# A top-256 threshold search on VectorE: loop written out, candidate made directly from the decision

### Which function is being tuned?

```python
def block(args):
    qb, qib, wib, pb = args
    sc = indexer_scores(qib, wib, ki_all)
    sc = jnp.where(k_pos[None, None, :] <= pb[None, :, None], sc, -jnp.inf)
    _, idx = lax.top_k(sc, n_keep)          # n_keep = 256
    k_sel, v_sel = gather_kv(idx)
    return sparse_attend(qb, k_sel, v_sel, idx <= pb[None, :, None])
```

### Which lines change?

`cur`, `flip` and `bit` go. With `sel` the decision as 0 or 1, the candidate of round n+1 is `(sel << (31-n)) ^ ahead`, where `ahead` is the candidate of round n with bit 31-n and bit 30-n turned over; `ahead` needs no decision and is made while the counts are under way. The loop becomes 31 rounds in a row with constants for the bits. The decision's sign-extending shift pair goes, and the join moves behind the decision of the sample tile.

```diff
@@ -1167,7 +1167,7 @@
     v.one = m.small[:, 256:257]
     v.reln = m.small[:, 260:264]
     v.bound = m.small[:, 320:326]
-    v.cur, v.cand, v.flip, v.bit, v.sel = (m.ints[:, 8 * k:8 * k + 8] for k in range(5))
+    v.ahead, v.cand, v.sel = (m.ints[:, at:at + n] for at, n in ((0, 7), (8, 8), (32, 8)))
     v.ints7 = m.ints[:, 40:42]
     return v
 
@@ -1418,12 +1418,14 @@
     dve.tensor_scalar(m.rstd[:, 0:SEGW], v.iss, cand[:, 6:7], None, ALU.is_ge, ALU.add, accum_out=v.part[:, 0:1]).then_inc(s["dve_part"], 1)
     for i in range(2, ON_ACT):
         ch.go(dve.tensor_scalar(junk_at(m, i), mask_at(m, i), cand[:, i - 2:i - 1], None, ALU.is_lt, ALU.add, accum_out=v.cnt[:, i - 2:i - 1]))
-    ch.join()
+    if n:
+        following = 1 << (30 - n) if n < 31 else 0
+        ch.go(dve.tensor_scalar(v.ahead, v.cand[:, 0:7], (1 << (31 - n)) | following, None, ALU.bitwise_xor))
     dve.wait_ge(s["pe_cnt"], n + 1)
     ch.go(dve.tensor_scalar(v.sel[:, 6:7], m.ps[:, 0, 0:1], float(KEEP), None, ALU.is_ge))
+    ch.join()
     dve.wait_ge(s["act_cnt"], n + 1)
     ch(dve.tensor_tensor(v.sel[:, 0:6], v.cnt[:, 0:6], v.bound, ALU.is_le))
-    ch(dve.tensor_scalar(v.sel[:, 0:7], v.sel[:, 0:7], 31, 31, ALU.logical_shift_left, ALU.arith_shift_right))
 
 
 def last_tie(dve, ch, m, v, i):
@@ -1445,14 +1447,6 @@
 PENALTY = 3.4e38
 
 
-def decide_bit(dve, ch, m, s, v, n, bit, following):
-
-    ch.mark(dve.scalar_tensor_tensor(v.cand[:, 0:7], v.cur[:, 0:7], bit, v.flip[:, 0:7], ALU.bitwise_or, ALU.bitwise_xor), s["dve_cand"], n + 1)
-    ch.go(dve.tensor_scalar(following, bit, 1, None, ALU.logical_shift_right))
-    count_all(dve, ch, m, s, v, n)
-    ch(dve.scalar_tensor_tensor(v.cur[:, 0:7], v.sel[:, 0:7], bit, v.cur[:, 0:7], ALU.bitwise_and, ALU.bitwise_or))
-
-
 def vector_select(dve, ch, m, s, a, o):
     v, ps = index_views(m), m.ps
 
@@ -1460,19 +1454,18 @@
     for i in range(2, TT - 1):
         width = P * (i + 1)
         ch(dve.memset(v.bound[:, i - 2:i - 1], float(width - KEEP if i < ON_ACT else width - 2 * KEEP + 1)))
-    ch(dve.memset(v.bit, 1 << 30))
     ch.mark(dve.memset(v.cand, 0), s["dve_cand"], 1)
     count_all(dve, ch, m, s, v, 0)
-    ch(dve.tensor_scalar(v.cur[:, 0:7], v.sel[:, 0:7], -(1 << 31), None, ALU.bitwise_and))
-    ch(dve.tensor_scalar(v.flip[:, 0:7], v.sel[:, 0:7], 0x7FFFFFFF, -1, ALU.bitwise_and, ALU.bitwise_xor))
-    bits = v.bit[:, 0:1], v.bit[:, 1:2]
-    with dve.Fori(0, 15) as i:
-        start = ch.enter(i, 16)
-        for k in range(2):
-            decide_bit(dve, ch, m, s, v, i * 2 + (k + 1), bits[k], bits[1 - k])
-        ch.leave(start, 16, 15)
-    decide_bit(dve, ch, m, s, v, 31, bits[0], bits[1])
-    ch(dve.tensor_tensor(v.cand[:, 0:7], v.cur[:, 0:7], v.flip[:, 0:7], ALU.bitwise_xor))
+
+    ch(dve.tensor_scalar(v.ahead, v.sel[:, 0:7], -1.0, None, ALU.add))
+    ch.mark(dve.tensor_scalar(v.cand[:, 0:7], v.ahead, 1 << 30, None, ALU.bitwise_xor), s["dve_cand"], 2)
+    for n in range(1, ROUNDS):
+        count_all(dve, ch, m, s, v, n)
+        ins = dve.scalar_tensor_tensor(v.cand[:, 0:7], v.sel[:, 0:7], 31 - n, v.ahead, ALU.logical_shift_left, ALU.bitwise_xor)
+        if n < ROUNDS - 1:
+            ch.mark(ins, s["dve_cand"], n + 2)
+        else:
+            ch(ins)
     thr = v.cand.bitcast(F32)
     for i in range(ON_ACT, TT - 1):
         last_tie(dve, ch, m, v, i)
```

### Where does the old version spend its time?

The page is one execution under the profiler, slowest core; times in us unless marked ns, Lnnn a source line. Parts: engine busy times, 40 slices in busy tenths (PEclk is TensorE's granted clock), DMA queues, the critical chain, the costliest instruction groups (busy, mean ns, idle before and its releaser), DMA issues.

```text
span 2343.6 us, 27461 instructions
## 1 busy us (share of the span) xinstructions
PE 1735.7 (74%) x9013; PEld 898.1 (38%) x9014; DVE 1071.3 (46%) x2310; ACT 629.0 (27%) x976; POOL 244.4 (10%) x365
## 2 busy tenths in 40 slices
PE   3499996467765543996889759889952667798984
PEld 2264553355331111564556433333322333233333
DVE  2501224882828898763202343233345952233325
ACT  1301122003626642652210222111223141111112
POOL 0000000000130000003500011110030002111003
PEclk9699997668995555998889869999975777899996
DMA  5300001001157740007720067656650027776546
GB/s 214 152 0 2 6 4 29 11 6 26 36 154 262 267 179 0 2 1 251 279 87 1 2 219 244 238 203 228 206 175 26 4 76 255 275 240 252 171 149 224
DMA packets 128446, 302.24 MB, mean 129 GB/s; under 512 B 29245, under 2 KB 71737, under 8 KB 122185
## 3 DMA queue, kind: packets, MB, share of 16 engines
q1 hardware_dynamic: 86033, 148.29, 19.0%
q0 software_dynamic: 35392, 127.38, 15.8%
q10 hardware_dynamic: 6912, 25.17, 2.7%
HBM read 457.97 MB, written 40.20 MB: 213 GB/s over the span
## 4 chain that ended last, share of the span: by engine, by line
PE 38%; DVE 12%; DMA 8%; issue 4%; ACT 2%; POOL 1%; SPq 1%; POOLq 0%; DVEq 0%; ACTq 0%
PE ps L2047 12%; PE ps L2061 6%; PE ps L1759 5%; DMA arena<-in_w_up_dram 4%; DMA arena<-y_rows,slots 2%; PE ps L2032 2%; PE ps L1640 1%; PE ps L1989 1%; PE ps L1698 1%; PE ps L1650 1%; PE ps L1672 1%; DVE arena L2549 1%; DVE arena L1420 1%; DVE hT L564 1%; PE ps L1720 1%
## 5 line engine op out<-in xcount | busy, mean ns | idle before, releaser
L2047 PE MATMUL ps<-arena,hT 128*64 x768 | 357.7, 621 | 55.1 <-issue 25.7
L2048 PE MATMUL ps<-arena,hT 128*64 128x512 f32 x768 | 357.8, 621 | 0.0
L2287 DVE COPY arena<-arena 128x4096 f32 x48 | 110.4, 2301 | 299.4 <-PE ps L2048 260.6
L2047 PEld LDWEIGHTS ps<-arena,hT 128*64 128x64 f32 x768 | 105.5, 143 | 269.0 <-issue 269.0
L2061 PE MATMUL ps<-arena,hT 128*64 x384 | 175.0, 598 | 5.9 <-DVE arena L2295 5.9
L2062 PE MATMUL ps<-arena,hT 128*64 128x512 f32 x384 | 175.0, 598 | 0.0
L437 PE MATMUL ps<-arena,hT 128*128 128x512 f32 (+5 forms) x576 | 172.9, 462 | 1.2 <-ACT arena L522 1.2
L437 PEld LDWEIGHTS ps<-arena,hT 128*128 128x128 f32 (+1 forms) x576 | 93.6, 183 | 75.4 <-issue 70.4
L1759 PE MATMUL ps<-hT,arena 128*128 128x352 f32 x384 | 116.8, 468 | 0.6 <-DVE hT L1907 0.6
L1403 ACT ACTIVATE arena<-arena,ints 128x768 f32<-128x768 f32 (+2 forms) x96 | 99.1, 1033 | 59.0 <-DVE ints L1450 46.8
L2120 ACT ACTIVATE hT<-ps 128x256 f32<-128x256 f32 x48 | 18.4, 384 | 345.7 <-PE ps L2048 345.7
(11 more groups left out here) (473 smaller groups left out, 2937.7 us busy)
## 6 DMA issues: line engine op xcount, KB each, us to landing
arena<-in_w_gate_dram SPq DMA_DIRECT2D x48, 1024.0 KB
arena<-in_w_up_dram SPq DMA_DIRECT2D x48, 1024.0 KB
arena<-in_w_down_dram SPq DMA_DIRECT2D x48, 1024.0 KB
arena<-in_w_gate_dram POOLq DMA_DIRECT2D x48, 1024.0 KB
arena<-in_w_up_dram POOLq DMA_DIRECT2D x48, 1024.0 KB
arena<-in_w_down_dram POOLq DMA_DIRECT2D x48, 1024.0 KB
arena<-in_w_ada_dram SPq DMA_DIRECT2D x40, 1024.0 KB, 5.1
y_rows<-hT ACTq DMA_DIRECT2D x48, 512.0 KB, 2.8
```

Of the source, the lines that this page charges most:

```text
L2047: pe.matmul(ps[0:HP, 2 + k % 2, :], v.xt[:, k % 2, d, 0:HP], v.wa[:, bass.ds(slot + d * 512, 512)], start=(d == 0), stop=(d == DT - 1))
L2048: last = pe.matmul(ps[HP:P, 2 + k % 2, :], v.xt[:, k % 2, d, HP:P], v.wf[:, d * 512:d * 512 + 512], start=(d == 0), stop=(d == DT - 1))
L2287: mark(dve.tensor_copy(v.wf[:, 0:4096], v.wb[:, bass.ds(slot, 4096)]), s["dve_cg"], nth(i, k, 1) + base)
```

### How long did it take before?

| | before |
|---|---|
| median of 3 runs | 2351.11 us (2344.01 to 2352.9) |
| profiled execution, its own time | 2345.28 us |
| profiled execution, span | 2343.6 us |
| mean granted TensorE clock | 0.834 |
| PE busy | 1735.7 us (74%) |
| DVE busy | 1071.3 us (46%) |
| ACT busy | 629.0 us (27%) |
| search, first to last L1423 | 707.0 to 855.2 us |
| in 707 to 858 us: DVE busy | 132.98 us of 151.00 |
| in 707 to 858 us: ACT busy | 101.72 us |
| in 707 to 858 us: PE busy | 87.94 us, granted clock 0.56 |
| in 707 to 858 us: DMA share | 0.70, 250 GB/s |

### What was expected?

VectorE's serial chain was taken to set the search's pace. Savings of 13 + 7.1 - 1.6 - 1, with the rounds' edges about 18 us, gave 2333 us, range 2325 to 2342.

### What happened to the run time?

The edit saved 0.87% of the run time.

| | before | after |
|---|---|---|
| median of 11 runs each | 2347.35 us (2339.28 to 2354.36) | 2324.13 us (2319.72 to 2341.05) |
| ratio, 95% interval | | 0.9913 (0.9891 to 0.9936) |
| profiled execution, its own time | 2345.28 us | 2319.72 us |
| profiled execution, span | 2343.6 us | 2318.0 us |
| first to last start of the sample count (L1418) | 148.2 us | 125.7 us |

The account below looks back on a forecast made before the run.

Parts of the forecast that it names:

- VectorE's own chain sets the pace of the search: Search rounds: strictly serial, ScalarE idles 46.8 us waiting for the candidate; TensorE and the weight transfers have slack.
- Writing the loop out is worth 7.1 us: VectorE's search loop: writing it out takes away 15 turns, together 7.1 us of idle time.
- 0.42 us a round shorter: Decision to next count: three small instructions go, less 0.12 us for the join; net 0.42 us in 31 rounds, 13 us.
- less 0.05 us for `ahead`: Instruction making `ahead`, filled in behind the counts on VectorE: charged 0.05 us a round, 1.6 us.
- the rounds with a late matmul: Few rounds waiting for the count's matmul (5.5 us in two waits): hardly shrink, TensorE's row turn unchanged; minus 1 us.
- the moved join: Join behind the sample-row decision: L1425 starts 0.20 us after L1423 instead of 0.08, 0.12 us lost a round.
- the candidate's instruction, taken to stay at 0.23 us: Instruction making the next candidate on VectorE: not among the three small instructions taken out, no saving forecast for it.
- The saving reaches the end: After the search: what follows waits for its thresholds on VectorE, so the gain should reach the kernel's end.
- Straight code might stall VectorE by 0.9 us a round: Fetching some 500 straight instructions during weight loads: 28 us lost against 18 won, 2361 us; slower by over 0.5% 0.04.

### Why was the prediction right, and where it was too small?

The main cause: between the counts of one round and those of the next stands a chain of small dependent VectorE instructions, 31 times in a row, and VectorE has nothing else to do meanwhile. The change shortened it from 1.18 us (1.64 us at a turn of the loop) to 0.66 us. That took 22.5 us from the search, from 148.2 to 125.7 us, and the kernel went from 2347.35 to 2324.13 us (medians; ratio 0.9913, 0.9891 to 0.9936).

What each part is worth was measured by stages. With the loop alone written out the search (from the first start of the sample count to the last) took 141.7 us: 6.5 us less. With the bit a constant besides, 136.4 us: 5.3 us. The direct candidate, with neither mask nor `cur`, brought it to 125.7 us: 10.7 us. The reverse way agrees: with the mask instruction put back into the changed kernel the search took 131.9 us, 6.2 us more; and with the short decision inside the hardware loop it took 138.5 us, so the decision pays without the written-out loop.

Point by point:

- VectorE's own chain sets the pace of the search: right, but for two rounds. With the mask instruction put back, one more link of 0.20 us in 30 rounds cost the full 6.2 us. ScalarE's wait for the candidate fell from 46.8 to 24.3 us and did not vanish.
- Writing the loop out is worth 7.1 us, read from the idle time at its turns: nearly right. By the lengths of the rounds in the kernel before it is 6.6 us; written out alone, it shortened the search by 6.5 us.
- The decision was forecast 0.42 us a round shorter, less 0.05 us for `ahead`: too small. Rounds without a turn went from 4.38 to 3.87 us, 0.51 us. This is the step that failed, in two terms; the rounds with a late matmul, below, are a third and smaller one.
- The first of these terms is the moved join, put at a loss of 0.12 us a round, and `ahead`, put at another 0.05. From the last count's accumulator read to the decision on the prompt tiles passed 0.19 us before and pass 0.26 after: 0.07 us lost in place of 0.17. The delay that was forecast did come: the decision on the prompt tiles starts 0.18 us after that on the sample tile in place of 0.07. But the join in its old place had a price too, which was left out: the first instruction behind it started 0.12 us after the start of the last read. Now `ahead` starts together with that read. With the join alone put back in its old place the ordinary round took the same 3.87 us (search 126.1 us) and the stretch to the decision 0.27 us: moving the join cost nothing, and `ahead` costs 0.07 to 0.08 us.
- The second is the candidate's instruction, taken to stay at 0.23 us. It takes 0.17 us, since its scalar is now a constant in the instruction and no longer a column of SBUF. With the old operations and a constant it took 0.17 us as well, and with the new operations and a column 0.23 us.
- The two rounds in which the count's matmul comes late were taken to keep their length, which was charged with 1 us: wrong. They went from 6.29 to 5.08 and from 8.80 to 7.88 us, 2.1 us in all, no less than their neighbours. In the longer one TensorE waits 4.11 us for a ScalarE copy of the weight product that stands behind ScalarE's counts, and the count's matmul comes behind that product; so the wait ends earlier when the counts do (read from the trace, not tried alone). Together the two still take 5.2 us more than two ordinary rounds, and whether an earlier copy would free them was not tried.
- Put together: the sum was 17.5 us; 31 rounds of 0.14 us more (0.51 for 0.37) are 4.3 us, the late rounds 1.2 us (a gain of 0.2 for a loss of 1), the loop -0.5 us (6.6 for 7.1), which makes 22.5 us, as measured.
- The saving reaches the end: right as far as the runs can tell. The search was shorter by 6.5 us with the loop alone written out, 11.8 with the bit a constant besides, 9.7 with the short decision in the loop, 16.3 with the mask put back and 22.5 in the changed kernel; by the ratios those kernels were faster by 7, 15, 16, 14 and 20 us, each interval containing the search's figure.
- Straight code might stall VectorE by 0.9 us a round: it did not. Rounds of the old decision written out took 4.38 us, as those without a turn took in the loop. In the changed kernel two ordinary rounds took 4.00 us in place of 3.87; what held them is not shown. On fetching, the Trainium skill ("Advanced Engine Details and Errata", ISA Cache) gives a cache line as 16 KB, 256 instructions; what shows here is that one of the instruction queues moved 50 packets where it moved 47 over the kernel.
- The forecast of 2333 us stood on a before of 2351.11 us, a median of 3 runs; over 11 runs it is 2347.35 us, and the median after, 2324.13 us, lies 0.9 us under the range of 2325 to 2342. 18 us were forecast and 20 to 23 us came. Of the 9 us between forecast and median, 4 come from the before that the forecast stood on and 5 from the gain put too small. The moved join, the kept price of the candidate and the late rounds all erred against the change, and only the loop, by 0.5 us, for it.

On such chains the Trainium skill ("VectorE: DVE Perf Modes", Rules for kernel authors) advises: "Minimize op *count*, not sems". The trace agrees with the first half: one link more cost 0.20 us a round. On the second half it differs for instructions of 1 to 7 columns: two with no wait between them start 0.06 to 0.08 us apart as a rule, two with a wait 0.18 to 0.26 us apart.

### What carries over to other kernels?

In a serial search, count the dependent instructions between a decision and the next piece of work, and multiply by the rounds: here a link was worth 0.20 us a round, although none took over 0.23 us and VectorE was only 46% busy over the kernel. Work out ahead all that does not need the decision, so that one instruction joins the two: on the same engine such an instruction, which waits for nothing, cost about 0.07 us here, and a link 0.20. When a loop is written out, turn what it kept in SBUF into constants: that was worth 5.3 us where the loop's own turns were worth 6.6.

### What did the runs show of the hardware?

- A turn of VectorE's hardware loop, with waits on values in registers, cost 0.46 us (rounds of 4.84 us against 4.38), and left 0.47 to 0.51 us of idle time in the trace. The Trainium skill ("Advanced Engine Details and Errata", Control Flow Timing) puts a branch at about 51 ns and a compare-and-branch at about 108 ns; the turn measured here is longer than both together, and which part of it takes the rest was not tried.
- `scalar_tensor_tensor` on 7 int32 columns: 226 ns with a [128, 1] scalar in SBUF, 166 ns with a constant. Both times held for or with xor and for and with or, in the old decision, and for shift with xor, in the new.
- Over the search the weight transfers moved 308 GB/s in place of 261, at a DMA share of 0.85 in place of 0.73, and a 1 MB block took 7.2 us from issue to landing in place of 5.0. TensorE waited 0.2 us in all for them. At that share little slack is left: a still shorter round may meet the transfers next, which was not tried.
- Two VectorE instructions of 1 to 7 columns with no wait between them started 0.06 to 0.08 us apart as a rule. Behind a wait for the one before it was 0.18 to 0.21 us, and 0.26 where that one took 0.23.
